# FFN weight scales from sums of squares on ACT instead of maxima on DVE

## The diff under test

The maximum over a raw block becomes a sum of squares, taken on ACT by one activation with an accumulator, and copied as bf16 into `peak_b`. TensorE spreads and adds it over the partitions as before. DVE forms the power of two from the root of the sum's exponent, in five scalar steps instead of four. DVE keeps the row scaling of down blocks. The activation for the first block stands behind the wait for `pads`, as does a Silu of one element. TensorE waits before each spread until the previous value has been read.

```diff
+        def spread_next(out, n, number, read):
+            pe.wait_ge(S["fs_d"], read)
+            spread_peaks(out[:, n:n + 1], n, number)
...
+        def square_sum(s, loaded, number, rows, name=None, value=None):
+            act.wait_ge(S[f"w3_s{s}"], loaded)
+            if name:
+                act.wait_ge(S[name], value)
+            act.activation(squares[:, 0:rows * P], wraw3[s][:, 0:rows, :].rearrange("p k c -> p (k c)"), ACT.Square,
+                           accum_out=w_sum[:, s:s + 1]).then_inc(S["wq_d"], 1)
+            act.wait_ge(S["wq_d"], number - 3)
+            copy(peak_b[:, s:s + 1], w_sum[:, s:s + 1]).then_inc(S["fp_d"], 1)
...
         act.wait_ge(S["pads"], 4)
+        act.activation(f_scl[:, 27:28], eps_t, ACT.Silu)
+        square_sum(0, 64 + 16 * 10, 4, KB)
...
-            def pair_of(i, more):
+            def pair_of(i, follows, later):
+                pp = pair - KB
+                if follows == "up":
+                    square_sum(1, i * 16 + (64 + 16 * (pp + 10)), i * 2 + (2 * pp + 5), KB)
...
+                    if h == 0 and follows == "down":
+                        square_sum(1, 64 + 16 * (i + pp + 10), i * 2 + (2 * pp + 5), ng - 1, "rw_d", 8 * gi + 2)
...
                     copy(gsp[0][:, i, 0:T_P], ct[1][:, 0:T_P], scale=g_scale)
                     copy(gsp[0][:, i, T_P:T], ct[1][:, T_P + 2:TU - 2], scale=g_scale).then_inc(S["gh_d"], 1)
...
+                if later == "up":
+                    square_sum(0, i * 16 + (64 + 16 * (pp + 11)), i * 2 + (2 * pp + 6), KB)
+                else:
+                    square_sum(0, 64 + 16 * (i + pp + 11), i * 2 + (2 * pp + 6), ng - 1, "rw_d",
+                               8 * gi + (1 if follows == "up" else 3))
...
+        def root_scale(s, found, before, bank):
+            top, scale, inverse = f_top[:, s:s + 1], f_scale[:, s:s + 1], f_next[:, s:s + 1]
+            dve.wait_ge(S["fp_f"], found)
+            dve.tensor_scalar(top, bank[:, s:s + 1], 2.0 ** -100, None, ALU.max).then_inc(S["fs_d"], 1)
+            dve.wait_ge(S["fs_d"], before + 1)
+            dve.tensor_scalar(top.bitcast(I32), top.bitcast(I32), EXPONENT, None, ALU.bitwise_and).then_inc(S["fs_d"], 1)
+            dve.wait_ge(S["fs_d"], before + 2)
+            dve.tensor_scalar(top.bitcast(I32), top.bitcast(I32), -0.5, float(204 * ONE_EXP), ALU.mult, ALU.add
+                              ).then_inc(S["fs_d"], 1)
+            dve.wait_ge(S["fs_d"], before + 3)
+            dve.tensor_scalar(scale.bitcast(I32), top.bitcast(I32), EXPONENT, None, ALU.bitwise_and).then_inc(S["fs_d"], 1)
+            dve.wait_ge(S["fs_d"], before + 4)
+            dve.tensor_scalar(inverse.bitcast(I32), scale.bitcast(I32), -1.0, float(254 * ONE_EXP), ALU.mult, ALU.add
+                              ).then_inc(S["fs_d"], 1)
...
-        def down_peak(s, loaded, ng, number):
+        def scale_rows(s, loaded, ng):
             dve.wait_ge(S[f"w3_s{s}"], loaded)
             rows = wraw3[s][:, 0:ng - 1, :]
             dve.tensor_tensor(rows, rows, g_inv[:, 0:ng - 1].rearrange("p (k a) -> p k a", a=1).broadcast_to([P, ng - 1, P]),
                               ALU.mult).then_inc(S["rw_d"], 1)
-            dve.wait_ge(S["rw_d"], number)
-            dve.tensor_reduce(out=peak_b[:, s:s + 1], in_=rows.rearrange("p k c -> p (k c)"), axis=AX,
-                              op=ALU.max, apply_absolute_value=True).then_inc(S["fp_d"], 1)
...
-        peak(0, 64 + 16 * 10)
         dve.wait_ge(S["sqrt4"], 3)
         link(dve.reciprocal(rstd4[:], rstd4[:]))
...
-                            up_scale(h, i * 2 + (2 * pp + h + 4), i * 6 + (6 * pp + 3 * h + 6), psT)
-                    if h == 0:
-                        if follows == "up":
-                            peak(1, i * 16 + (64 + 16 * (pp + 10)))
-                        else:
-                            down_peak(1, 64 + 16 * (i + pp + 10), ng, 8 * gi + 2)
+                            root_scale(h, i * 2 + (2 * pp + h + 4), i * 10 + (10 * pp + 5 * h + 6), psT)
+                    if h == 0 and follows == "down":
+                        scale_rows(1, 64 + 16 * (i + pp + 10), ng)
...
-                if later == "up":
-                    peak(0, i * 16 + (64 + 16 * (pp + 11)))
-                else:
-                    down_peak(0, 64 + 16 * (i + pp + 11), ng, 8 * gi + (1 if follows == "up" else 3))
+                if later == "down":
+                    scale_rows(0, 64 + 16 * (i + pp + 11), ng)
```

More of the change, by code:

```diff
@@ L289, in build @@
     x_gain = f_scl[:, 16:24]
+    w_sum = f_scl[:, 24:26]
     x_peaks = sb("x_peaks", [P, 3 * KB])
@@ L409, in build @@
     g_found, g_top, g_scale, g_inv = g_scl[:, 0:1], g_scl[:, 1:2], g_scl[:, 2:3], g_scl[:, 8:16]
-    sb5("g_stays", [P, (2 * max(GROUPS) * T - (max(GROUPS) - 1) * T - 2 * T - 4 * P - 16)])
+    squares = sb5("squares", [P, D], BF16)
+    sb5("g_stays", [P, (2 * max(GROUPS) * T - (max(GROUPS) - 1) * T - 2 * T - 4 * P - 16 - 512)])
     edges = sb5("edges", [P, 4, 2 * FB])
@@ L425, in build @@
              "ms4_f sqrt4 x2h x2l on4 ones_d up_f up_free u_free edge_d edge_o edgeT_f edgeT_e ct_a c1_d silu_d gm_d gh_d gl_free dn_f dn_free "
-             "hold_pe cm_d ssq_d va_d vb_d ca_d cb2_d scd iv_d gx_d rw_d "
+             "hold_pe cm_d ssq_d va_d vb_d ca_d cb2_d scd iv_d gx_d rw_d wq_d "
              "wa_d wp_f ws_d gs_d gh2_d fp_d fp_f fs_d fi_d xp_d xs_d onb dst_a dst_m idr ms_o ms_i rt_o rt_i state_d yT_f yT_free y_o0 y_o1 pads hold_dve hold_pool dchain").split()
@@ L1082, in up @@
                     if c == 2:
-                        spread_peaks(psT[:, h:h + 1], h, i * 2 + (blk - 2 * KB + h + 4))
+                        spread_next(psT, h, i * 2 + (blk - 2 * KB + h + 4), i * 10 + (5 * (blk - 2 * KB + h + 4) - 18))
             if gi == 0:
@@ L1119, in down @@
                         if c == 1 and not (final and isinstance(i, int) and i == 3):
-                            spread_peaks(tops[:, s:s + 1], s, i * 2 + (blk - 2 * KB + s + 4))
+                            spread_next(tops, s, i * 2 + (blk - 2 * KB + s + 4), i * 10 + (5 * (blk - 2 * KB + s + 4) - 18))
                     if final and isinstance(i, int) and i == 0 and s == 0:
@@ L1529, in pair_of @@
                                    bias=cbias[:, bass.ds(b, 1)]).then_inc(S["ct_a"], 1)
-                    if h == 1 and not more:
+                    if h == 0 and follows == "down":
+                        square_sum(1, 64 + 16 * (i + pp + 10), i * 2 + (2 * pp + 5), ng - 1, "rw_d", 8 * gi + 2)
+                    if h == 1 and follows != "up":
                         act.wait_ge(S["u_free"], i * 2 + (2 * f0 + 3))
                         act.activation(ct[0][:], ct[0][:], ACT.Silu).then_inc(S["silu_d"], 1)
-                    act.wait_ge(S[f"w3_s{h}"], i * 16 + (64 + 16 * (pair + 2)))
-                    act.wait_ge(S["fs_d"], i * 6 + (6 * pair + 3 * h + 9 - 48))
-                    if more:
+                    act.wait_ge(S["fs_d"], i * 10 + (10 * pp + 5 * h + 11))
+                    if follows == "up":
                         up_high(h)
@@ L1549, in pair_of @@
                     copy(g_last[0][:, T_P:T], ct[1][:, T_P + 2:TU - 2]).then_inc(S["gh_d"], 1)
-            with act.Fori(0, ng - 1) as i:
-                pair_of(i, True)
-            pair_of(ng - 1, False)
+                if later == "up":
[3 more added lines that the diff above has]
+                               8 * gi + (1 if follows == "up" else 3))
+            with act.Fori(0, ng - 2) as i:
+                pair_of(i, "up", "up")
+            pair_of(ng - 2, "up", "down")
+            pair_of(ng - 1, "down", "down")
             pair += ng
@@ L1560, in _, with down @@
                     copy(edge_rows[:, x, :], psT[0:4 * FB, 512 * x:512 * x + P]).then_inc(S["edgeT_e"], 1)
-            def down(i):
+            def down(i, follows, later):
+                pp = pair - KB
                 for s in range(2):
-                    if not (final and isinstance(i, int) and i == 3):
-                        act.wait_ge(S[f"w3_s{s}"], i * 16 + (64 + 16 * (pair + 2)))
+                    if follows:
                         act.wait_ge(S["dn_f"], i * 6 + (24 * gi + 3 * s + 3))
-                        act.wait_ge(S["fs_d"], i * 6 + (6 * pair + 3 * s + 9 - 48))
-                        if isinstance(i, int) and i == 3:
+                        act.wait_ge(S["fs_d"], i * 10 + (10 * pp + 5 * s + 11))
+                        if follows == "up":
                             up_high(s)
@@ L1571, in down @@
                             down_high(s, ng)
+                    if s == 0 and follows == "up":
+                        square_sum(1, i * 16 + (64 + 16 * (pp + 10)), i * 2 + (2 * pp + 5), KB)
+                    elif s == 0 and follows:
+                        square_sum(1, i * 16 + (64 + 16 * (pp + 10)), i * 2 + (2 * pp + 5), ng - 1, "rw_d", i * 2 + (8 * gi + 4))
                     if final:
@@ L1582, in down @@
```

(24 more changed lines are left out.)

## The program it belongs to

```python
def conv_ffn(x, prev_u, g_ffn, w_up, conv_w, conv_b, w_down):   # x (1, T, 1024), w_up (1024, 5632), w_down (2816, 1024)
    T = x.shape[1]
    u = rms_norm(x, g_ffn) @ w_up
    up = jnp.concatenate([prev_u, u], axis=1)
    c = conv_w[0] * up[:, :T] + conv_w[1] * up[:, 1:T + 1] + conv_w[2] * up[:, 2:T + 2] + conv_b
    a, b = jnp.split(c, 2, axis=-1)
    out = (jax.nn.silu(a) * b) @ w_down
    return x + out, up[:, -(CONV_W - 1):]
```

## The kernel as it stood

| what | value |
|---|---|
| median of 3 runs | 1905.04 us |
| profiled execution, its own time | 1909.14 us |
| its span | 1907.5 us |
| TensorE (PE) busy | 1772.9 us (93%) |
| DVE busy | 1233.7 us (65%) |
| ACT busy | 785.6 us (41%) |
| mean granted TensorE clock | 0.981 |
| DVE maxima of up blocks in the loops, L2014 | 42, 1216 ns each |
| DVE maxima of down blocks, L2048 | 24, 1000 ns each |
| ACT table loads from 1100 us on | 14, 1283 ns each |
| TensorE waits for `peak_b` L2048, from 1100 us on | 6.4 us on psT, 2.9 us on psS |

### One profiled run, no edit

One profiled execution on the slowest core, in us unless ns is written; L12 is line 12 of the kernel. 1 busy time (PEld: TensorE's weight loads), 2 busy tenths in 40 slices (PEclk: granted clock), 3 DMA queues, 4 the chain that ended last, 5 costly groups with the idle time before them and its releaser, 6 DMA issues.

```text
span 1907.5 us, 31719 instructions
## 1 busy us (share of the span) xinstructions
PE 1772.9 (93%) x12053; PEld 1220.5 (64%) x12053; DVE 1233.7 (65%) x2620; ACT 785.6 (41%) x1350; POOL 104.3 (5%) x176
## 2 busy tenths in 40 slices
PE   5989999999999999986999989999999999999887
PEld 3556666666656565655989956666666656666565
DVE  6465656556475757677553488886558875588842
ACT  5546555555555556556121244442113321133311
POOL 3110101010000000000000000000000000000011
PEclk9989999999999999997999999999999999999999
DMA  6250606051313132212333211111111111111121
GB/s 188 82 164 14 182 1 195 1 148 47 94 57 92 58 86 64 59 59 80 126 115 104 69 34 50 49 44 44 45 45 44 44 49 52 45 44 44 41 86 47
DMA packets 151099, 137.92 MB, mean 72 GB/s; under 512 B 7800, under 2 KB 133858, under 8 KB 150992
## 3 DMA queue, kind: packets, MB, share of 16 engines
q1 hardware_dynamic: 134176, 78.29, 15.2%
q0 software_dynamic: 16816, 58.18, 9.6%
HBM read 109.24 MB, written 27.21 MB: 72 GB/s over the span
## 4 chain that ended last, share of the span: by engine, by line
PE 70%; DVE 12%; ACT 7%; issue 6%; DMA 4%; POOL 1%; DVEq 0%; SPq 0%; ACTq 0%; POOLq 0%
PE bank L752 39%; PE psS L752 15%; PE psO L752 10%; PE psT L968 2%; DMA gate<-gate_scr 2%; DMA cum_s<-c_scr 2%; ACT sc L1387 1%; DVE sc L1886 1%; ACT pT_h L1155 1%; DVE peak_w L1628 1%; PE bank L780 1%; PE psT L752 1%; DVE m_a L1993 1%; DVE ct L2139 1%; DMA x_tm<-in_x_prompt 1%
## 5 line engine op out<-in xcount | busy, mean ns | idle before, releaser
L752 PE MATMUL bank<-xn_hi,w_h 128*128 128x364 f16 (+1 forms) x984 | 316.1, 321 | 7.6 <-DVE xn_lo L1615 2.4
L752 PE MATMUL bank<-xn_lo,w_h 128*128 128x364 f16 (+1 forms) x984 | 315.5, 321 | 0.0
L752 PE MATMUL bank<-xn_hi,w_l 128*128 128x364 f16 (+1 forms) x984 | 315.3, 320 | 0.0
L752 PE MATMUL psS<-x_h,wf_h 128*128 128x364 f16 (+1 forms) x528 | 167.9, 318 | 0.1
L752 PE MATMUL psS<-x_h,wf_l 128*128 128x364 f16 (+1 forms) x528 | 167.7, 318 | 0.0
L752 PE MATMUL psS<-x_l,wf_h 128*128 128x364 f16 (+1 forms) x528 | 167.7, 318 | 0.0
L1155 ACT ACTIVATE wf_h<-wraw,f_scl 128x1024 f16<-128x1024 f32 (+2 forms) x68 | 73.1, 1075 | 206.5 <-DVE f_scl L2025 206.5
L1528 ACT ACTIVATE ct<-u,vecs 128x1090 f32<-128x1090 f32 x44 | 57.0, 1297 | 224.3 <-DVE u L2127 205.1
L752 PEld LDWEIGHTS bank<-xn_hi,w_h 128*128 128x128 f16 x984 | 97.2, 99 | 71.3 <-issue 8.5
L752 PEld LDWEIGHTS bank<-xn_hi,w_l 128*128 128x128 f16 x984 | 97.2, 99 | 56.8 <-issue 2.0
L1615 DVE SCALAR_TENSOR_TENSOR pT_l<-psT,pT_h 128x1024 f16<-128x1024 f32 (+8 forms) x72 | 54.4, 756 | 117.9 <-ACT pT_h L1155 117.7
(11 more groups left out here) (394 smaller groups left out, 4157.3 us busy)
## 6 DMA issues: line engine op xcount, KB each, us to landing
wraw<-in_w_up SPq DMA_DIRECT2D x44, 512.0 KB, 3.9
wraw<-in_w_in SPq DMA_DIRECT2D x41, 512.0 KB, 7.6
gate<-gate_scr POOLq DMA_DIRECT2D x16, 544.0 KB, 4.7
wraw<-in_w_down SPq DMA_DIRECT2D x16, 448.0 KB, 3.8
cum_s<-c_scr POOLq DMA_DIRECT2D x8, 544.0 KB, 8.2
x_scr<-xT POOLq DMA_DIRECT2D x8, 544.0 KB, 7.9
sqq<-rt_scr SPq DMA_DIRECT2D x16, 272.0 KB, 4.4
sqk<-rt_scr SPq DMA_DIRECT2D x16, 272.0 KB, 5.6
```

The costliest lines, as they stand in the source:

```text
L752: return pe.matmul(out, w, x, start=first, stop=last, **kw)
```

## On the chip

Run time went up by 1.9%.

The changed kernel takes 1941.39 us (median of 4 runs, 1939.41 to 1942.65), the kernel before 1905.24 us beside it. The ratio is 1.0187, with a 95% interval from 1.0169 to 1.0205: 36 us slower. The forecast was 1940 us, in a range from 1928 to 1948.

A forecast was written before the change was run, and what follows sets the result against it. TensorE was taken to bound the up-projection loop, needing each next block's spread in order. The terms 24 + 3 + 8 + 1 = 36 us gave 1941 us; with some possibly hidden in overlaps it said 1940, range 1928 to 1948.

The forecast's parts named there:

- TensorE has no margin at the end of a pair: Up-projection loop, slot 0: DVE's maximum of 1.22 us begins at 1758.24 and the spread runs at 1759.52, margin gone already.
- "15 x 1.6 = 24 us": Three loops after the first: behind 15 pairs the sum follows the g_h copies and TensorE stands some 1.6 us each.
- "8 us" at the start: Ahead of the loop: first sum after pads and a 1.28 us table load, spread near 1133.3 instead of 1125.44.
- "3 us" at the ends of the groups: Three pairs before down blocks lose about 0.65 us each, the last pairs 0.25 each: 3 us.
- "About 1 us" in the last down blocks: Final down blocks: one more scalar step (0.15 us) delays the accumulations that the transposes wait for, about 1 us.
- The other side that was named: Pair ends: DVE, 2.4 us a pair lighter, starts tails early enough that ACT's sum lands before TensorE arrives: 1899 us.
- Silu's table loads: Chain before the sum: Silu's tables are loaded while DVE works on, so nothing there shortens the chain.

## Looking back

### Why the prediction was right

The kernel became 36 us slower because at the end of each pair the spread of the next block's magnitude, which TensorE takes in program order, now waits for a sum that ACT takes up last. The largest part is the up loops: behind 15 pairs the Square of 1.04 us, the read of the accumulator (0.19 us) and the copy (0.21 us) begin only when the g_h copies have ended, and a pair takes 23.9 us instead of 22.5. The sum for slot 0 put directly behind Silu, with nothing else changed, took the kernel from 1941 to 1915 us. The first sum, put in front of the wait for the pads as well, brought it to 1908.

That the total came out within 1 us of the foreseen 36 owes something to luck. In the traces the terms for the pairs, the start and the ends of the groups were 4.2 us too large together, the one for the last down blocks 2.9 us too small, and 2.0 us of that were the clock, for which the sum had no term.

Point by point:

- That TensorE has no margin at the end of a pair was right. With the weight sum cut in half the Square shrank by 0.43 us and TensorE's wait by 0.44 us.
- For the wait behind the g_h copies, "15 x 1.6 = 24 us" was foreseen; it measured 21.6 us (15 x 1.44). The wait is 1.45 us and not 1.6; the instructions overlap a little (the next begins about 0.1 us before the one before it has ended), which adding them one by one leaves out.
- "8 us" at the start, for a first sum that ACT takes only behind the pads and a table load, measured 5.8 us up to the first spread and 6.9 with the next one. The reason was right in one half: the pads hold ACT back for 5.9 us behind DVE's reciprocal. The table load of 1.28 us that the prediction put behind that wait stands ahead of it in the trace (1120.96, against the Silu at 1128.16) and costs nothing. Moving the Silu and the first sum ahead of the wait gave back 4.6 us by the medians and 6.1 us of these stretches.
- "3 us" at the ends of the groups measured 1.0 us for the pairs before the down blocks (2 foreseen) and 1.3 us for the last pairs (0.8 foreseen).
- "About 1 us" in the last down blocks, for one more scalar step, was too small: the stretch grew by 3.9 us. The step was priced by its own length of 0.15 us, but a scalar step that waits for the one before begins 0.19 us behind it, and the last two steps, formerly 0.07 us apart, are now chained too. So TensorE's longest wait there rose from 1.5 to 1.9 us. The five steps make 1.8 us of the 3.9: where no lower clock was granted, the stretch took 62.3 us with four steps (the kernel before with the Silu requested once) and 64.2 us with five (the changed kernel with the first sum early). The other 2.0 us are TensorE's clock: the stretch took 63.6 us before, 1.3 more than 62.3, and 67.5 us after, 3.3 more than 64.2. With the maxima back on DVE and the five steps kept the kernel took 1909.2 us, 3.8 us over the kernel before, so the five steps and what came with them are a tenth of the loss.
- The other side that was named, that a lighter DVE would start its tail early enough, did not come about: the tail starts when TensorE's last chunk of the pair arrives and not when DVE is free. In the pair shown on the timeline DVE now waits 2.19 us for that chunk, where it waited 0.81 us before. The price named for that case, 1899 us, had no sum beside it; with both sums early enough the kernel took 1908.4. There is a gain that the prediction did not see: once nothing is left at the end of the chain ahead of the spread, a pair takes 22.17 us, TensorE busy throughout, and not the 22.5 us of before.
- Silu's table loads were put down as costless, rightly: requested once on the otherwise untouched kernel they changed nothing (ratio 0.9992, interval 0.9981 to 1.0004).

The sums on ACT can therefore pay, but not at the places that this change gave them, and not by themselves: taken early, with nothing else moved, they left the kernel at 1908.4 us. With the same early sums, the spread of the down blocks behind the third chunk and the scalar steps behind the third accumulation, the kernel takes 1888.0 us, 0.9904 of the kernel before. The same two later places with the maxima left on DVE give 1895.8 us, so some 8 us of the 18 came with the sums on ACT. Maxima taken earlier on DVE, which might give a part of these 8 us, were not tried.

### What to carry to other kernels

When work moves to an engine that is mostly idle, ask where in that engine's order it stands: its idle time is spent in waits, and an instruction behind such a wait starts when the wait ends, however early its own input was there. Put an operation directly behind the last thing that it needs, ahead of waits that it doesn't need. A small operation that the bounding engine takes in program order (here a matmul of one column) is a place to look first: see how long before it its input is ready, and whether the operation can stand later in the stream; after each such repair read the waits again, since a chain that was moved back by 1 us may meet the next one.

### What the runs showed of the hardware

TensorE's granted clock fell after some of the longer waits and not after others, and the same wait could be followed by either. At the end of the first group TensorE waits 2.33 us in the kernel before (until 1306.19), and 2.32 us in the same kernel with only Silu's table requested once (until 1306.33). In the first it was then at half (1.2 of 2.4 GHz) for a part of the following 5 us; in the second it stayed at full speed through the same work. The stretches (length; busy us of PE, PEld, DVE, ACT, POOL; granted clock, DMA share, GB/s), first of the kernel before, then of the one with the table requested once:

```profile
1306.20:1308.20 2.00, 2.00 (x12) 1.21 (x13) 1.27 (x3) 0.00 (x0) 0.00 (x0) 0.83 0.63 189
1308.20:1311.20 3.00, 3.00 (x12) 1.61 (x11) 0.00 (x0) 0.00 (x0) 0.00 (x0) 0.55 0.00 0
```

```profile
1306.33:1308.33 2.00, 2.00 (x14) 1.30 (x15) 1.28 (x3) 0.00 (x0) 0.00 (x0) 1.00 0.64 189
1308.33:1311.33 3.00, 3.00 (x21) 2.38 (x19) 0.88 (x4) 0.00 (x0) 0.00 (x0) 1.00 0.00 0
```

12 matmuls in 3 us against 21. From this spread to the next it is 12.95 us in the one and 11.27 us in the other, 1.7 us that belong to no wait. The same holds at the other two group ends. Nine of the kernels here have a wait of 2.3 to 3.2 us at each of the three, and in 19 of these 27 places the mean clock of the next stretch was 0.82 to 0.90, in the other 8 it was 1.00. In the three profiled executions with the late spread, whose waits there are at most 1.1 us, it was 1.00 in all nine places. The changed kernel kept full speed behind its wait at the end of the second group, where the kernel before had 0.57 for 2.2 us, and in the last group it lost the clock twice, behind the wait and once more:

```profile
1849.00:1852.00 3.00, 1.75 (x11) 1.45 (x9) 1.89 (x8) 0.57 (x1) 0.00 (x0) 1.00 0.00 0
1852.00:1856.00 4.00, 3.37 (x15) 2.48 (x16) 2.70 (x5) 3.09 (x9) 0.18 (x1) 0.62 0.11 34
```

Behind the longest wait, 6.18 us ahead of the first up spread, the changed kernel ran at half clock for over 2 us, and that block took 12.56 us against 11.09 before:

```profile
1129.70:1132.00 2.30, 2.22 (x9) 1.15 (x10) 1.05 (x7) 1.92 (x5) 0.00 (x0) 0.50 0.00 0
```

The 15 waits of 1.42 to 1.46 us in the up loops brought no such fall: the clock was 1.00 in the stretches from 1154.7 to 1297, 1385 to 1560 and 1678 to 1822 us. So a removed wait of 2.3 us or more can be worth up to 1.7 us beyond its length, and whether it is differs between executions with the same wait.

An activation with constant scale over 1024 columns took 1.04 us (the Square) where one with a scale per partition took 1.13 us (the high part of the weights). The Trainium skill, "ScalarE: Activation LUTs", section "What ACT_TABLE_LOAD costs", prices the first at 186 ns and 0.833 ns for each column, which makes 1039 ns by an estimate; this trace agrees. The accumulator adds an instruction of its own of 0.19 us.
